# Layer norm statistics during the convolution, its last step shared with ScalarE and GpSimd, split score groups, attention first in the last tile

## The edit

Six things are changed.

- `bn_stats` of the first 512 channels of each of the 16 rows is listed right after the convolution of channel group 4 of a half, and has a small buffer for each row (`bst`, 16 in place of 4). `bn_stats` of the other 512 channels stays in `lnorm`.
- The last step of the layer norm (times the reciprocal deviation, plus `lnb`) stays one VectorE instruction for the even rows of a group and for rows 14 and 15. For the other odd ones it becomes a ScalarE Copy with the scale and a GpSimd add.
- In the first and the last tile of stage M the score matmuls are two groups of two PSUM banks in place of one of four.
- In the last tile of stage M all four attention blocks are listed ahead of the merge and the output projection of the tile before; until now they were interleaved with them.
- The scheduler's preference for a ScalarE operation without a table change holds only while the other one has waited for under 5 us.
- Modelled costs of several operations are raised (the `fixed` arguments, scores, av), which changes the static order; those edits are left out of the diff below but for the ones on lines that change anyway.

```diff
-                    near = [i for i in now if ops[i].table in (None, table) and i < pick + 150]
+                    near = [i for i in now if ops[i].table in (None, table) and i < pick + 150 and t - wait[e][pick] < 5.0]
...
-    bst = [buf("bst%d" % i, sm + 1.375 + 0.0625 * i, [12], F32) for i in range(4)]
+    bst = [buf("bst%d" % i, 115 + 0.0625 * i, [12], F32) for i in range(16)]
...
-    def lnorm(s, rows):
+    def stats(r, j):
+        st = bst[r]
+        dve(lambda e: e.bn_stats(out=st.t[:, 6 * j:6 * j + 6], in_=y.t[:, r, 512 * j:512 * j + 512]),
+            [y.v(r, slice(512 * j, 512 * j + 512))], [st.v(slice(6 * j, 6 * j + 6))], 512, fixed=0.15, tag="ln")
+
+    def lnorm(s, rows, early=True):
         n = len(rows)
         k = ln_n[0] % 2
...
         for q, r in enumerate(rows):
-            st = bst[r % 4]
-            for j in range(2):
-                dve(lambda e, r=r, j=j, st=st: e.bn_stats(out=st.t[:, 6 * j:6 * j + 6], in_=y.t[:, r, 512 * j:512 * j + 512]),
-                    [y.v(r, slice(512 * j, 512 * j + 512))], [st.v(slice(6 * j, 6 * j + 6))], 512, tag="ln")
-            dve(lambda e, q=q, st=st: e.bn_aggr(out=mv.t[:, q, :], in_=st.t[:]), [st.v()], [mv.v(q)], 50, tag="ln")
+            st = bst[r]
+            if not early:
+                stats(r, 0)
+            stats(r, 1)
+            dve(lambda e, q=q, st=st: e.bn_aggr(out=mv.t[:, q, :], in_=st.t[:]), [st.v()], [mv.v(q)], 50, fixed=0.26, tag="ln")
...
         for q, r in enumerate(rows):
             yv = y.v(r)
             dve(lambda e, q=q, yv=yv: e.scalar_tensor_tensor(out=yv.ap, in0=yv.ap, scalar=mv.t[:, q, 0:1], in1=lng.t[:],
-                                                             op0=ALU.subtract, op1=ALU.mult), [yv, mv.v(), lng.v()], [yv], D, tag="ln")
-            dve(lambda e, q=q, yv=yv: e.scalar_tensor_tensor(out=yv.ap, in0=yv.ap, scalar=rv.t[:, q:q + 1], in1=lnb.t[:],
-                                                             op0=ALU.mult, op1=ALU.add), [yv, rv.v(), lnb.v()], [yv], D, tag="ln")
+                                                             op0=ALU.subtract, op1=ALU.mult), [yv, mv.v(), lng.v()], [yv], D, fixed=0.14, tag="ln")
+            if q % 2 and r < 14:
+                act(yv, yv, AF.Copy, D, scale=rv.v(slice(q, q + 1)), tag="ln")
+                pool(lambda e, yv=yv: e.tensor_tensor(out=yv.ap, in0=yv.ap, in1=lnb.t[:], op=ALU.add), [yv, lnb.v()], [yv], 2.2, tag="lnadd")
+            else:
+                dve(lambda e, q=q, yv=yv: e.scalar_tensor_tensor(out=yv.ap, in0=yv.ap, scalar=rv.t[:, q:q + 1], in1=lnb.t[:],
+                                                                 op0=ALU.mult, op1=ALU.add), [yv, rv.v(), lnb.v()], [yv], D, fixed=0.14, tag="ln")
             k_ = sor[s].n % len(sor[s].items)
             o = sor[s].next()
             act(o.v(), yv, AF.Silu, D, tag="ln")
...
         elif step[0] == "conv":
             conv(step[1], step[2])
+            if step[2] == 4:
+                for r in range(16):
+                    stats(r, 0)
...
-            bs = bank(4, keep=2)
+            apart = t in (0, NT - 1)
+            b4 = [bank(2, keep=2), bank(2, keep=2)] if apart else [bank(4, keep=2)] * 2
+            bf = lambda i, b4=b4, apart=apart: b4[i // 2].banks[i % 2 if apart else i]
+            PB = lambda i, f, b4=b4, apart=apart: PS(b4[i // 2], i % 2 if apart else i, f)
-            def scores(bs=bs, p=p):
+            def scores(which, bf=bf, p=p):
                 out = []
-                for hf in range(lo, 2):
...
-                for i in range(2):
+                for i in range(2) if 1 in which else ():
...
             kv = [kn.v(p, k) for k in keys[lo:]]
-            last_s = mm([PS(bs)], scores, kv + [qn.v(slice(4 * p, 4 * p + 4), slice(q0, q0 + 128))], 0.45, tag="scores")
+            qv = qn.v(slice(4 * p, 4 * p + 4), slice(q0, q0 + 128))
+            if apart:
+                mm([PS(b4[0])], lambda f=scores: f([0]), kv + [qv], 0.33, tag="scores")
+                last_s = mm([PS(b4[1])], lambda f=scores: f([1]), kv + [qv], 0.33, tag="scores")
+            else:
+                last_s = mm([PS(b4[0])], lambda f=scores: f([0, 1]), kv + [qv], 0.57, tag="scores")
...
+        if t == NT - 1:
+            for n in range(4):
+                att(t, n)
         for n in range(4):
-            if t < NT:
+            if t < NT - 1:
                 att(t, n)
```

More of the change, by code:

```diff
@@ L492, in act @@
             ins.append(bias)
+        if isinstance(scale, View):
+            ins.append(scale)
         outs = [out]
@@ L497, in fn @@
         def fn(e):
-            kw = dict(out=out.ap, in_=in_.ap, func=func, bias=bias.ap if isinstance(bias, View) else bias, scale=scale)
+            kw = dict(out=out.ap, in_=in_.ap, func=func, bias=bias.ap if isinstance(bias, View) else bias,
+                      scale=scale.ap if isinstance(scale, View) else scale)
             if accum is not None:
@@ L771, in glu @@
                 out=zv.ap, in0=tf.t[:].rearrange("p (m r) -> p r m", r=16), scalar=1.0, in1=v.ap, op0=ALU.add, op1=ALU.mult),
-                [PS(ba), tf.v()], [zv], T, fixed=0.2, tag="glu")
+                [PS(ba), tf.v()], [zv], T, fixed=0.55, tag="glu")
         dma("sp", "zo%d" % (c % 2), z_d[c, :, :, 128 * s:128 * s + 128], zf.t[:], [zf.v()], [("z", c, s)], 128 * 2048 * 3, tag="z")
@@ L931, in qkv @@
                 out=ov.ap, in0=v.ap, scalar=qkg.t[:, gi:gi + 1], in1=r_.t[:], op0=ALU.mult, op1=ALU.mult),
-                [PS(b), r_.v(), qkg.v()], [ov], T, tag="qkv")
+                [PS(b), r_.v(), qkg.v()], [ov], T, fixed=0.2, tag="qkv")
     def vproj(t, n):
@@ L950, in att @@
         for p in range(2):
-            bs = bank(4, keep=2)
+            apart = t in (0, NT - 1)
+            b4 = [bank(2, keep=2), bank(2, keep=2)] if apart else [bank(4, keep=2)] * 2
+            bf = lambda i, b4=b4, apart=apart: b4[i // 2].banks[i % 2 if apart else i]
+            PB = lambda i, f, b4=b4, apart=apart: PS(b4[i // 2], i % 2 if apart else i, f)
             keys = [old, new]
-            def scores(bs=bs, p=p):
+            def scores(which, bf=bf, p=p):
                 out = []
-                for hf in range(lo, 2):
+                for hf in range(lo, 2) if 0 in which else ():
                     for i in range(2):
-                        out.append((ps[:, bs.banks[i], 256 * hf:256 * hf + 256], kn.t[64 * i:64 * i + 64, p, keys[hf], :],
+                        out.append((ps[:, bf(i), 256 * hf:256 * hf + 256], kn.t[64 * i:64 * i + 64, p, keys[hf], :],
                                     qn.t[64 * i:64 * i + 64, 4 * p:4 * p + 4, q0 + 64 * hf:q0 + 64 * hf + 64], True, True))
-                for i in range(2):
+                for i in range(2) if 1 in which else ():
                     for r in rows:
-                        out.append((ps[64 * r:64 * r + 64, bs.banks[2 + i], 0:256],
+                        out.append((ps[64 * r:64 * r + 64, bf(2 + i), 0:256],
                                     kn.t[64 * i:64 * i + 64, p, keys[1 - r], 64 * r:64 * r + 64],
@@ L971, in att @@
                 ev, pv, bv = e_.v(i, c), p_.v(i, c), EB[p].v(i, c)
-                act(ev, PS(bs, i, lambda a, c=c: a[:, c]), AF.Exp, T - 256 * lo, tag="exp")
+                act(ev, PB(i, lambda a, c=c: a[:, c]), AF.Exp, T - 256 * lo, tag="exp")
                 pool(lambda e, ev=ev, pv=pv, bv=bv: e.tensor_tensor(out=pv.ap, in0=ev.ap, in1=bv.ap, op=ALU.mult),
@@ L975, in att @@
             for i in range(2):
-                act(e_.v(2, slice(256 * i, 256 * i + 256), p=mp), PS(bs, 2 + i, lambda a: a[mp, 0:256]), AF.Exp, 256, tag="exp")
+                act(e_.v(2, slice(256 * i, 256 * i + 256), p=mp), PB(2 + i, lambda a: a[mp, 0:256]), AF.Exp, 256, tag="exp")
             ev, pv, bv = e_.v(2, p=mp), p_.v(2, p=mp), EB[p].v(2, p=mp)
@@ L998, in mms @@
                 return out
-            mm([PS(bo)], mms, [p_.v(), ones.v()] + [vb.v(k) for k in keys[lo:]], 0.85, tag="av", after=[last_s])
+            mm([PS(bo)], mms, [p_.v(), ones.v()] + [vb.v(k) for k in keys[lo:]], 0.95, tag="av", after=[last_s])
             d_ = tfMr.next()
@@ L1027, in merge @@
                 dve(lambda e, v=PS(b), s_=s_: e.scalar_tensor_tensor(out=s_.t[:], in0=s_.t[:], scalar=1.0, in1=v.ap,
-                                                                     op0=ALU.add, op1=ALU.mult), [PS(b), s_.v()], [s_.v()], T, tag="merge")
+                                                                     op0=ALU.add, op1=ALU.mult), [PS(b), s_.v()], [s_.v()], T, fixed=0.27, tag="merge")
             mv = mg.v(fc)
@@ L1049, in outp @@
                 dve(lambda e, v=PS(b), xv=xv: e.scalar_tensor_tensor(out=xv.ap, in0=v.ap, scalar=0.5, in1=xv.ap,
-                                                                     op0=ALU.mult, op1=ALU.add), [PS(b), xv], [xv], T, tag="outp")
+                                                                     op0=ALU.mult, op1=ALU.add), [PS(b), xv], [xv], T, fixed=0.25, tag="outp")
```

## The computation

```python
def layernorm(x, g, b):                       # over the 1024 channels
    mu, var = mean(x), mean((x - mu) ** 2)
    return (x - mu) * rsqrt(var + EPS) * g + b

x = x + 0.5 * swiglu_ffn(rmsnorm(x, ffn1_norm), ffn1_w_in, ffn1_w_out)
h = rmsnorm(x, mix_norm)
u_conv, q, k, v, g_conv, g_attn = split(h @ w_in)
# causal depthwise convolution of width 31 over GLU(u_conv), layer norm, silu, projection
a = silu(layernorm(conv(glu(u_conv)) + dw_bias, ln_g, ln_b)) @ conv_w_proj
# window of 128 keys, 16 query heads, 4 key heads, RMS norm of q and k, bias, sinks
b = sliding_window_gqa(q, k, v, ...) @ attn_w_o
x = x + (sigmoid(g_conv) * a + sigmoid(g_attn) * b) @ w_out
x = x + 0.5 * swiglu_ffn(rmsnorm(x, ffn2_norm), ffn2_w_in, ffn2_w_out)
```

## Where the time went without the edit

| | us |
|---|---|
| median of 3 runs | 3030.97 (3026.97 to 3032.85) |
| profiled execution, its own time | 3027.36 |
| its span, slowest core | 3025.8 |
| spans of the 8 cores | 3010.8 to 3025.8 |
| busy: TensorE (PE) | 2960.6 (98%) |
| busy: VectorE (DVE) | 1243.8 (41%) |
| busy: ScalarE (ACT) | 812.8 (27%) |
| busy: GpSimd (POOL) | 692.5 (23%) |

### Profiler output for the unedited kernel

How to read it: one execution, slowest core, us unless ns; L and a number is a source line. 1 busy time by engine, 2 the same in 40 slices (tenths; PEclk the granted TensorE clock), 3 DMA queues, 4 the chain that set the end, 5 groups by cost and what they waited for, 6 DMA issues and landing times.

```text
span 3025.8 us, 43181 instructions; the slowest of 8 cores (3010.8 to 3025.8 us)
## 1 busy us (share of the span) xinstructions
PE 2960.6 (98%) x15416; PEld 1365.8 (45%) x15416; DVE 1243.8 (41%) x1828; ACT 812.8 (27%) x1488; POOL 692.5 (23%) x721
## 2 busy tenths in 40 slices
PE   6999999999999999999899999999999999999998
PEld 3444444444444445454444444434444444444443
DVE  4333345433335223846545555544323333223333
ACT  4111123211113222414665565542211111111110
POOL 2100012100003435184264444553000000000000
PEclk9999999999999999999999999999999999999999
DMA  7514149513137677967925555589342148231102
GB/s 181 85 31 70 33 105 248 110 22 60 22 91 207 148 162 176 217 131 219 205 59 149 145 152 153 157 228 220 128 86 42 22 76 237 71 63 35 18 1 111
DMA packets 330158, 353.66 MB, mean 117 GB/s; under 512 B 228320, under 2 KB 230368, under 8 KB 329952
## 3 DMA queue, kind: packets, MB, share of 16 engines
q1 hardware_dynamic: 294816, 252.30, 29.1%
q0 software_dynamic: 35136, 98.62, 19.8%
HBM read 294.27 MB, written 117.44 MB: 136 GB/s over the span
## 4 chain that ended last, share of the span: by engine, by line
PE 86%; DMA 5%; DVE 3%; SPq 3%; issue 2%; ACT 1%; POOL 0%; DVEq 0%; ACTq 0%; POOLq 0%
PE ps L480 86%; SPq L516 1%; DMA zsh<-z_s 1%; SPq L513 1%; DMA z_s<-zfm 1%; DVE bst L828 1%; DMA x<-x 1%; DMA xM<-x 1%; DVE y L836 1%; DVE y L838 1%; DMA sig_s<-tfB 0%; ACT et L501 0%; DVE zfm L770 0%; DMA wup<-w1u 0%; DMA x<-xM 0%
## 5 line engine op out<-in xcount | busy, mean ns | idle before, releaser
L480 PE MATMUL ps<-hA,wup 128*128 128x512 bf16 x5632 | 1227.3, 380 | 3.5 <-ACT hA L501 3.5
L480 PEld LDWEIGHTS ps<-hA,wup 128*128 128x128 bf16 x5632 | 551.2, 98 | 669.6 <-issue 8.7
L644 DVE TENSOR_TENSOR hid<-ps,tfA 128x512 bf16<-128x512 f32 x346 | 239.2, 691 | 894.8 <-PE ps L480 876.6
L480 PE MATMUL ps<-wdn,hid 128*128 128x512 bf16 x2768 | 604.9, 379 | 0.0
L501 ACT ACTIVATE tfA<-ps 128x512 f32<-128x512 f32 x352 | 209.8, 597 | 1442.1 <-PE ps L480 1442.1
L658 DVE SCALAR_TENSOR_TENSOR x<-ps,x 128x512 f32<-128x512 f32 x512 | 351.8, 691 | 230.1 <-PE ps L480 229.8
L480 PEld LDWEIGHTS ps<-wdn,hid 128*128 128x128 bf16 x2768 | 270.9, 98 | 326.5
L480 PE MATMUL ps<-hB,wG 128*128 128x512 bf16 x1024 | 229.2, 379 | 0.1
L480 PE MATMUL ps<-hB,wS 128*128 128x512 bf16 x1024 | 224.0, 379 | 0.0
L501 ACT ACTIVATE tfB<-ps 128x512 f32<-128x512 f32 x192 | 112.1, 596 | 312.2 <-PE ps L480 267.4
L973 POOL TENSOR_TENSOR pt<-et,EB 128x512 bf16<-128x512 bf16 (+1 forms) x128 | 147.0, 1169 | 196.4 <-ACT et L501 196.1
(11 more groups left out here) (80 smaller groups left out, 1899.2 us busy)
## 6 DMA issues: line engine op xcount, KB each, us to landing
x<-x SPq DMA_DIRECT2D x96, 512.0 KB, 6.9
sig_s<-tfB SPq DMA_DIRECT2D x128, 256.0 KB, 4.6
sg<-sig_s SPq DMA_DIRECT2D x128, 256.0 KB, 3.4
wup<-w1u POOLq DMA_DIRECT2D x44, 512.0 KB, 6.8
wup<-w2u POOLq DMA_DIRECT2D x44, 512.0 KB, 6.5
xM<-x SPq DMA_DIRECT2D x32, 512.0 KB, 5.7
x<-xM SPq DMA_DIRECT2D x32, 512.0 KB, 4.4
out<-x SPq DMA_DIRECT2D x32, 512.0 KB, 3.0
```

The lines of the kernel that those rows point to most:

```text
L480: inst = e.matmul(o, l, r, start=st, stop=sp)
L644: dve(lambda e, v=PS(bb), tf=tf, hv=hv: e.tensor_tensor(out=hv.ap, in0=v.ap, in1=tf.t[:], op=ALU.mult), [PS(bb), tf.v()], [hv], T)
```

## Measured

Run time went down by 0.84%.

The changed kernel took 3008.1 us (median of 6 runs; the lowest 2998.43), the kernel before, run beside it, 3032.68. The ratio of the two is 0.9916, with a 95% interval of 0.9902 to 0.993: 25 us faster, where 14 were forecast. Ratios leave out executions in which one die ran at a lower clock; in some profiles cores 0 to 3 had a lower clock in stage B, so stretches are compared on the mean of cores 4 to 7.

A forecast was written before the change was run, and what follows sets the result against it. The prediction took TensorE, busy for 98% of the span, to bound the kernel. Its terms, 8 + 1 + 8 - 3 = 14 us off, gave 3017 us, range 3007 to 3028.

The forecast's parts named there:

- new collisions from the changed order: Whole kernel: collisions from the changed instruction order, together with the GpSimd add, were to take back 3 us.
- The layer norm term, 8 us: End of stage B: VectorE's group of four rows falls from 16.4 to about 11 us, removing a TensorE stall; 8 us won.
- the stall of 4.76 us: Start of stage M: TensorE's wait, with SiLUs ahead of the squares of q and k, was to go.
- Sharing the last step: Layer norm, end of stage B: two last steps taken off VectorE save it 2.4 us per group of four rows.
- The last tile, 8 us: Last tile of stage M: scores move ahead to where merge matmuls fill gaps; 8 of 14.5 us lost are won.
- The two waits of 2 us for exponentials: Last tile: scores that waited 2 us each for exponentials were to move ahead.
- the single `cact` buffer: Last tile: this buffer still makes a wait, so only 8 of 14.5 us lost were counted as won.
- The first tile, 1 us for the split scores: First tile of stage M, its later part: split scores were to give about 1 us.
- only TensorE's idle time and low clock can be won: Whole kernel: TensorE is busy 98% of the span; only its losses where the change acts, some 36 us, are winnable.
- still hang on ScalarE: Later in the first tile: q, k, v and attention stay tied to ScalarE; split scores give only about 1 us there.

## Review

### Why the time fell by more than forecast, for another reason than forecast

The forecast was faster, 3017 us, in a range of 3007 to 3028, and 3008.1 was measured: the sign and the range held, the reasons mostly did not. That the time fell inside the range is in good part luck. Stage M, the attention stage, is counted below from the end of the last gate matmul to the end of the last q or k matmul, on the mean of cores 4 to 7.

**The main cause** is the static order that the corrected costs of the scheduler give. The kernel before with the new costs alone, not one operation changed, took 3012.46 us against 3032.08 (ratio 0.9937, 0.992 to 0.9954). The changed kernel with the old costs took 3034.64 us against 3032.53 (1.0012, 1.0001 to 1.0023): all other edits together, under the old costs, gain nothing. The prediction had this as "new collisions from the changed order", a loss of 3 us with the GpSimd add. This is the step that failed. An order made from a cost model is right only as far as the costs are. Idle time in stage M went from 17.4 us to 10.6 with the costs alone, and to 7.1 in the changed kernel. Of the two halves of the costs, those of stage B (GLU and layer norm) carry it by the trace: with them alone put back to the old values stage M took 529.9 us, with those of stage M alone put back 517.2, against 514.7 in the changed kernel and 534.0 in the old one. All eight kernels with the new costs of stage B have stage M at 514.7 to 524.0 us, the three with the old ones at 529.9 to 534.0.

One place shows how the costs of one stage improve the next. The old costs gave VectorE 15.0 us for a layer norm group of four that takes 16.5. So the order had a SiLU ahead of the second square of q and k on ScalarE as if its input were there: ScalarE sat idle for it for 6.04 us, and TensorE waited 4.75 us for the square (core 5). With the costs raised and nothing else changed the square goes first, and that wait is 0.4 us. In stage B the GLU instruction of VectorE was modelled at 0.73 us and takes 1.02; TensorE's wait for the shuffled convolution input that it makes went from 3.5 us to 1.0 on core 5, and the gates ended 4.8 us earlier, a gain that the forecast did not count. For the other waits of stage M the way from the costs to the gain is argued, not shown. The scheduler's new rule on ScalarE's function tables is inert: the instruction order is the same with and without it.

**The layer norm term, 8 us.** It was forecast that VectorE limits the end of stage B, that a group of four rows falls from 16.4 us to 11, and that the stall of 4.76 us ahead of the first sums of q and k then goes. The group fell to 13.0 us. Of that, 3.2 us come from the statistics, as forecast (2.9), and what let them move was the buffer for each row, not the place in the list: listed late, they still ran early. Sharing the last step was forecast at 2.4 us and gave 0.3, for two VectorE steps beside two GpSimd adds took 4.58 us where four alone take 4.87. And the pace of the layer norm was not the limit: with the layer norm as before and the rest of the change kept, the kernel took 3009.43 us (0.9935, 0.9912 to 0.9958), not told apart from the 0.9916 of the full change. That SiLUs stood ahead of the squares was read rightly; the remedy was not VectorE's pace but ScalarE's order. With the old costs and all other edits VectorE was done 4.8 us after the last gate matmul in place of 11.9, and TensorE still waited 5.1 us. With the new costs and the old layer norm it was done 12.8 us after it, and the wait was 0.4 us. In the changed kernel the stall shrank only to 3.02 us. The edits of the layer norm are not without worth: with all else kept they shorten stage M from 520.6 to 514.7 us by the trace, 4.5 of it with the shared last step (520.8 against 516.3), though that step freed VectorE for so little. How is not shown.

**The last tile, 8 us.** Nothing. From the last q or k matmul to the end the changed kernel takes 1047.7 us where the old one took 1045.8. The two waits of 2 us for exponentials ahead of the scores did go, but others came: on every core 2.8 to 4.4 us for exponentials ahead of a weighted sum and 1.7 us for an attention output, and a merge waited for its gate load and held TensorE for up to 9.91 us on one core and not at all on three others. That the single `cact` buffer would cost something was named; the gate load was not. With the attention interleaved again and the scores split, that stretch took 1054.5 us: attention first pays only for the split.

**The first tile, 1 us for the split scores.** Too low: with joint scores in the changed kernel stage M took 524.0 us, not 514.7, and TensorE waited 3.0 us in it for exponentials, not 0.4. In time the two are 0.9942 (0.992 to 0.9963) and 0.9916, with intervals that overlap, so that the 9 us rest on the traces.

**What was right:** that only TensorE's idle time and low clock can be won, and how much of them lay around the first tile. The forecast put 12.2 us of idle and 8.8 of stretched work at 1450 to 1550 us, and stage M is 19.3 us shorter. But the prediction took most of this for out of reach (q, k, v and attention "still hang on ScalarE"), though the trace had the waits one by one, most of 0.4 to 3 us, on ScalarE, VectorE and GpSimd in turn, with ScalarE, the fullest of them, at 77% in that stretch (38.57 of 50 us). Such scattered waits beside engines with room hint at order rather than load, and the kernel with the new costs alone bore it out.

### What to carry to other kernels

Where a kernel's order comes from a modelled schedule, hold the modelled costs against the measured durations first; here a few corrected constants were worth 0.63%, more than any of the restructured operations. When such an edit comes with others, take it as a change of its own and time it alone, as one number in the model can move the orders of all engines. Add the modelled costs up along a chain of operations: here 1.5 us too few in a group of 16.5 put an operation ahead of one that was ready long before it. And before work is listed earlier, look at what kept it late: here it was a ring of four small buffers.

### What the runs showed of the hardware

VectorE and GpSimd hold each other up on float32 operands in SBUF. The multiply-add of 128x1024 with two tensor inputs takes VectorE 1.28 us alone and up to 3.39 us beside GpSimd's add of 128x1024, whose median was 3.34 us. In the layer norm group of core 5 that starts at 1387.48 us, VectorE's first multiply-add starts at 1392.27, 0.03 us before the add, and takes 1.28 us. Its second starts at 1393.47 beside the same add, which ends at 1395.77, and is done at 1396.85: 1.08 us later, little less than it takes alone. The next add, from 1395.73, takes 3.34 us. The Trainium skill, SBUF — State Buffer, section "SBUF: two separate sides", says that the two share one pair of ports as an exclusive lock, and that a VectorE instruction with two SBUF inputs takes part in it against a GpSimd one that reads SBUF. The trace agrees: the second multiply-add ends as if it had stood still until the add was over, and the statistics, which have one input, kept their 0.64 to 0.68 us beside the second add. How long the add takes with VectorE away from those ports no run shows. The Trainium skill, Perfetto Trace Analysis, section "Optimizing Scalar/DVE Operations", warns that moving work between these two engines might not help; here it brought VectorE 0.3 us of 13.3.

The granted clock does not follow from the length of a stall alone. After the same stall of 3.02 us in the changed kernel the next matmul took 0.59 us on core 3 and 0.38 on core 1, that is 1.2 GHz on the one and 2.4 on the other: the granted clock just behind it reads 0.50 on core 3 and 1.00 on core 1. Both had been busy at full clock before the stall. Core 3:

```profile
1441.65 0.59 PE L480 MATMUL ps<-sq,bones 128*128 128x512 bf16 x1 [3.02 <-ACT sq L504]
```

Core 1:

```profile
1440.02 0.38 PE L480 MATMUL ps<-sq,bones 128*128 128x512 bf16 x1 [3.02 <-ACT sq L504]
```

The GLU instruction of VectorE, which reads PSUM and SBUF in strides of 16 elements and writes bfloat16, took 1.02 us for 128x512, where the multiply-adds of 128x512 from PSUM without strides took 0.69 with a float32 result and 0.75 with a bfloat16 one. Which of the two strided inputs costs the time is not shown.
